# The low weight's matmul on 130 columns instead of 260 in a two-layer decoder

**Trace summary.** The page is one execution under the profiler, slowest core; times in us unless marked ns, Lnnn a source line. Parts: engine busy times, 40 slices in busy tenths (PEclk is TensorE's granted clock), DMA queues, the critical chain, the costliest instruction groups (busy, mean ns, idle before and its releaser), DMA issues.

```text
span 429.2 us, 7603 instructions; the slowest of 8 cores (414.6 to 429.2 us)
## 1 busy us (share of the span) xinstructions
PE 395.0 (92%) x3048; PEld 376.1 (88%) x3048; DVE 317.1 (74%) x455; ACT 251.8 (59%) x366; POOL 171.4 (40%) x135
## 2 busy tenths in 40 slices
PE   0699989699799999999799999999997999999997
PEld 0598867489799999999799999999997999999885
DVE  2785676948577787777896647897696887889981
ACT  3467366666466566575655434656753867778840
POOL 2218664534556666766211116785565000000000
PEclk9999995569999999999888888888888888899999
DMA  7999400445556787777799826776757699999931
GB/s 179 303 340 332 169 2 2 143 153 197 187 186 238 273 250 250 268 243 267 247 315 312 257 102 240 240 251 217 274 197 253 250 306 324 331 301 319 341 126 49
DMA packets 14434, 99.04 MB, mean 231 GB/s; under 512 B 1728, under 2 KB 1856, under 8 KB 2752
## 3 DMA queue, kind: packets, MB, share of 16 engines
q1 hardware_dynamic: 14400, 98.56, 67.9%
HBM read 98.03 MB, written 0.52 MB: 230 GB/s over the span
## 4 chain that ended last, share of the span: by engine, by line
PE 58%; POOL 22%; DVE 10%; issue 4%; ACT 3%; DMA 3%; SPq 0%; POOLq 0%; DVEq 0%; ACTq 0%
PE PS L554 15%; PE PS L309 15%; POOL SUM L1095 13%; PE PS L323 13%; PE PS L574 7%; POOL XSQ L1106 4%; PE PS L297 3%; DMA X<-in_x 3%; DVE SUM L946 2%; ACT SG L586 2%; POOL XSQ L1030 2%; DVE A L963 1%; DVE WR L764 1%; PE PS L448 1%; DVE PR L885 1%
## 5 line engine op out<-in xcount | busy, mean ns | idle before, releaser
L764 DVE TENSOR_TENSOR WR<-STG,WR 128x2048 fp32r<-128x2048 f32 x91 | 211.1, 2327 | 2.3 <-ACT WR L586 2.3
L586 ACT ACTIVATE WR<-STG 128x2048 fp32r<-128x2048 f32 (+1 forms) x93 | 175.7, 1892 | 21.5 <-DMA STG<-in_weights 10.5
L309 PE MATMUL PS<-H,WR 128*128 128x260 f32 (+1 forms) x1216 | 157.7, 292 | 0.3 <-ACT VTOK L586 0.3
L309 PEld LDWEIGHTS PS<-H,WR 128*128 128x128 f32 x1216 | 153.7, 198 | 2.3 <-issue 1.7
L1095 POOL TENSOR_TENSOR SUM<-SUM,RSB 128x260 f32<-128x260 f32 x30 | 76.5, 2551 | 41.3 <-DVE SUM L946 34.6
L554 PE MATMUL PS<-WR,H 128*128 128x256 f32 x528 | 71.6, 302 | 0.3 <-DVE H L775 0.3
L554 PEld LDWEIGHTS PS<-WR,H 128*128 128x128 f32 x528 | 70.2, 212 | 0.5 <-DVE H L775 0.5
L323 PE MATMUL PS<-A,WR 128*128 128x260 f32 (+1 forms) x480 | 65.3, 304 | 2.9 <-DVE A L953 2.8
L323 PEld LDWEIGHTS PS<-A,WR 128*128 128x128 f32 x480 | 64.5, 216 | 3.5 <-DVE A L953 3.2
L1030 POOL TENSOR_TENSOR XSQ<-X 128x130 f32<-128x130 f32 (+2 forms) x32 | 15.3, 488 | 65.0 <-DVE X L937 55.4
L574 PE MATMUL PS<-WR,A 128*128 128x512 f32 x132 | 31.0, 396 | 0.0
(11 more groups left out here) (102 smaller groups left out, 331.4 us busy)
## 6 DMA issues: line engine op xcount, KB each, us to landing
STG<-in_weights SPq DMA_DIRECT2D x91, 1024.0 KB, 6.3
X<-in_x SPq DMA_DIRECT2D x2, 516.0 KB, 8.2
STG<-in_weights SPq DMA_DIRECT2D x2, 512.0 KB, 10.2
out_x<-XT SPq DMA_DIRECT2D x2, 256.0 KB, 2.1
CONST<-in_constants SPq DMA_DIRECT2D x1, 322.0 KB, 14.1
POSI<-in_positions SPq DMA_DIRECT2D x1, 129.0 KB, 13.7
GT<-in_params SPq DMA_DIRECT2D x1, 45.5 KB, 2.0
```

What stands on the lines that cost most here:

```text
L309: i = mm(PS[:, bank, 0:n], WR[:, p % RING, w, c:c + P], H[:, :, k, tok], start=(k == 0 and w == 0), stop=(k == KT - 1 and w == 1))
L586: return nc.scalar.activation(dst, src, f, **kw)
L764: tt(WR[:, p % RING, 1, :], STG[:, p % STAGES, :], WR[:, p % RING, 0, :].bitcast(F32), ALU.subtract).then_inc(w_split, 1)
```

**Timings so far.**

| What | Value |
|---|---|
| time, median of 3 runs | 421.23 us (419.63 to 434.92) |
| span of the profiled execution, slowest core (core 1) | 429.2 us |
| span of the same execution on core 5 | 414.8 us |
| TensorE busy, core 1 | 395.0 us (92%) |
| VectorE, ScalarE, GpSimd busy, core 1 | 317.1, 251.8, 171.4 us |
| HBM read | 98.03 MB, 230 GB/s over the span |
| matmuls of `product` (line 309) and of `down_part` (line 323), core 1 | 1,216 and 480 records, 157.7 and 65.3 us |

**Task.**

```python
h = rms_norm(x, mix_norm[0]);  x = x + swa_sink_attention(h, ...)     # layer 0: sliding-window attention
h = rms_norm(x, ffn_norm[0]);  x = x + swiglu_ffn(h, ...)             # (silu(h Wg) * (h Wu)) Wd, 1024 -> 2816 -> 1024
h = rms_norm(x, mix_norm[1]);  x = x + short_conv_mixer(h, ...)       # layer 1: (B * conv3(C * U)) Wout
h = rms_norm(x, ffn_norm[1]);  x = x + swiglu_ffn(h, ...)
```

**Modification.** The high weight still multiplies the high and the low half of the operand. The low weight multiplies the high half alone (130 columns, or 128 for the own tokens), so the product of low with low is left out. In each accumulation the order is: high, low for the first block, and low, high for the others, so that the last matmul covers both halves. Loads, splits, semaphores and everything behind PSUM stay as they are.

```diff
         def product(p, bank, col, tok, fresh=None, rows=range(KT)):
 
-            n = 2 * width(tok)
+            n = width(tok)
             for k in rows:
                 if fresh is not None:
                     pe.wait_ge(n_lo, KT * fresh + k + 1)
-                for w in range(2):
-                    c = k * 256 + col
-                    i = mm(PS[:, bank, 0:n], WR[:, p % RING, w, c:c + P], H[:, :, k, tok],
-                           start=(k == 0 and w == 0), stop=(k == KT - 1 and w == 1))
+                c = k * 256 + col
+                if k == 0:
+                    mm(PS[:, bank, 0:2 * n], WR[:, p % RING, 0, c:c + P], H[:, :, k, tok], start=True, stop=False)
+                i = mm(PS[:, bank, 0:n], WR[:, p % RING, 1, c:c + P], H[:, 0, k, tok], start=False, stop=False,
+                       skip_group_check=True)
+                if k:
+                    i = mm(PS[:, bank, 0:2 * n], WR[:, p % RING, 0, c:c + P], H[:, :, k, tok], start=False, stop=(k == KT - 1))
             return i
...
-                for w in range(2):
-                    i = mm(PS[:, sums.banks[m % 3], 0:2 * n], WR[:, p % RING, w, c:c + P], operand(k),
-                           start=(k == 0 and w == 0), stop=(k == sums.kt - 1 and w == 1))
+                both = operand(k)
+                if k == 0:
+                    mm(PS[:, sums.banks[m % 3], 0:2 * n], WR[:, p % RING, 0, c:c + P], both, start=True, stop=False)
+                i = mm(PS[:, sums.banks[m % 3], 0:n], WR[:, p % RING, 1, c:c + P], both[:, 0, :], start=False, stop=False,
+                       skip_group_check=True)
+                if k:
+                    i = mm(PS[:, sums.banks[m % 3], 0:2 * n], WR[:, p % RING, 0, c:c + P], both, start=False,
+                           stop=(k == sums.kt - 1))
```

**Effect.** Change in run time: +0.61%.

The kernel takes 422.86 us after the change (median of 6 runs, 422.0 to 423.61) and 423.78 us before (median of 6, 419.63 to 451.0). In some executions some of the cores show a lower granted clock and take some 10 us longer or more, as in three of the six of the kernel before, so times are compared without these and stages on cores that are free of that. The ratio of after to before is then 1.0061, with a 95% interval of 1.0041 to 1.0081: no gain, and about 2.6 us of loss.

A forecast was written before the change was run, and what follows sets the result against it. The prediction took the first gate-up as bound by a POOL wait chain, the first down stage by TensorE, with the convolution's products on the chain; +24, +19, +15, +12 and +5 summed to +75, giving 496 us, range 465 to 512.

The forecast's parts named there:

- the narrow product falls to the price of plain f32, about four cycles a column, 217 ns: In each changed pair, the 130-column matmul would take about 217 ns in place of 108, so a pair takes 325 ns.
- +24: First gate-up: 16 pairs a tile take 5.2 us, above the 4.10 us loop; 22 x 1.1 us gives +24 us.
- +19: First down stage: 176 pairs at the higher narrow price cost +19 us.
- +15: Convolution's products: 192 pairs take 62.4 us for about 47, +15 us.
- +12: Attention's output and the convolution's output: 64 pairs each, +12 us together.
- +5 us: The queries' 64 pairs, partly under other work, cost +5 us.
- The other outcome that the prediction named: 130 columns take 54 ns: gate-up unchanged, first down gains up to 9 us, whole about 410 us; chance of faster 0.15.
- the piece of 37.89 us on the chain: First down stage, bound by TensorE: 352 matmuls of 260 columns in 37.89 us, 108 ns each, one column per cycle.
- The first gate-up is not bound by TensorE: First gate-up: its chain of waits has a 2.69 us POOL product returning every 4.10 us, and no matmul.
- priced as TensorE's: Convolution's products: 40.48 us on the chain, priced by 192 pairs of matmuls, 62.4 us for about 47.

**Why the prediction was wrong.**

I predicted 496 us, slower by 75 us; the kernel stayed within 1%, slower by 0.6%.

**The main cause of what was measured: the weight load, not the columns, fills the time beside a narrow matmul.** Each matmul brings its own load of 128x128 weights. A load takes about 108 ns at 2.4 GHz and runs under the one matmul just ahead of it. A wide matmul (260 columns) keeps TensorE for 120 ns, which hid the load; a narrow one (130 columns) streams in 60 ns, and then the next, wide matmul waits for its weights. So from one wide matmul to the next, a pair, it takes 232 ns in place of 240: about 109 beside the narrow one and 122 beside the wide one. When the high weight's load was cut to 64 of 128 columns, the pair fell to 184 ns and the first down stage from 46.7 to 39.4 us; when the low weight's load was cut instead, which lies under the wide matmul, nothing moved (231 ns). Why 260 columns take 120 ns, and not the 108 ns of one column per cycle, no run shows; the load is not the reason, since they took as long with half of it.

**The step that failed: "the narrow product falls to the price of plain f32, about four cycles a column, 217 ns".** There is no such penalty here. The matmul behind a narrow one starts 60 ns after it, which is about one column per cycle (54 ns) and not four. The neighbour from which the price was taken was badly chosen: the plain f32 product is issued as two instructions, the fp32r product as one, at 258 columns as at 130. All terms of the sum (+24, +19, +15, +12, +5 us) hung on this one price and fell with it.

**The other outcome that the prediction named, 130 columns at one per cycle, had the column price about right (54 ns, measured 60) and its gain wrong.** It gave the first down stage up to 9 us and the whole 410 us; the stage's matmuls gained 176 pairs x 8 ns = 1.4 us. What both lacked was the load as a term. The window of the first down stage that the prediction rested on hinted at it: weight loads busy 37.63 of 37.80 us, beside matmuls busy 37.80. Where two units are both full, relieving one gains little. The Trainium skill, "Perfetto Trace Analysis", section "Identifying the Most-Contended Engine", advises to judge how near TensorE is to its limit not by the busy share of its matmuls but by that of its weight loads and by MFU (the share of its peak arithmetic that the kernel does). By the loads' share the stage was full, and the trace agrees: 232 ns and not the 180 ns that streaming takes (60 and 120 ns). The share is a hint and not a price, though: the record of a load lasts 188 ns and the next starts 120 ns after it, so the records overlap, while the load itself needed 108 of the 120 ns.

**A count was read wrongly on the way.** I divided the piece of 37.89 us on the chain by 352 matmuls and got 108 ns, taking 40 records for missing. None is missing: all 352 are in the trace, in 45.5 us with a gap of 3.1 us, at a median of 120 ns from start to start; the piece of the chain held 312 of them. (The 480 records that I gave for this line of code leave out 128 of attention's output, which stand in a group of their own.) With the true 120 ns beside the load's 108, a narrow matmul could gain 12 ns at most and not 54; it gained about 8 ns a pair.

**"The first gate-up is not bound by TensorE" was right.** The product on GpSimd (POOL) returned every 4.11 us after the change as before, with no matmul on the chain of waits, and the stage took 91.6 us for 91.9. Without the low weight's matmul at all it still took 88.3 us on a core whose span was 409.9 us. So the largest changed stage had some 3 us to gain at most. The convolution's input products, which I had priced as TensorE's, did not get shorter either with half of the matmuls gone (49.2 us at a granted clock of 0.93, against 45.6 us at 1.00).

**Where the small loss came from.** On core 5 the convolution's input products gained 1.5 us (192 pairs x 8 ns), and four other stages lost: attention's output 2.4, first down 1.2, convolution's output 0.7, second gate-up 1.6 us. In the first down stage 1.4 us were won by the pitch, and a stretch of 6.8 us at half clock, which began in the gap of 3.49 us between two matmuls, cost more: with the gap filled by extra matmuls that stretch was gone and the stage took 44.4 us in place of 46.7, and 45.5 us before the change. Attention's output ran at a mean clock of 0.73 in place of 0.83, and the first 14 us of the second gate-up, where nothing was changed, at 0.75 in place of 0.88; on cores where the latter kept 0.88 the stage took 70.6 us, as before. That the clock is the cause was tried for the first down stage alone.

**What to carry to other kernels.**

Price a matmul with its own weights as a slot: the longer of its streaming (here 60 ns for 130 columns, 120 ns for 260) and the load of the next matmul's weights (here 108 ns for 128 columns); cutting columns below the load buys nothing, while a short load under the short matmul does. Read the weight load's busy share beside the matmul's before counting on either, and count how many matmuls a piece of the chain holds before dividing by the program's number. And ask of a stage first whether TensorE is on its chain at all: here the largest changed stage was a loop through GpSimd.

**What the runs showed of the hardware.**

- The load's time goes by the weights' columns: under a narrow matmul a load of 128 columns took 108 ns and one of 64 columns 59 ns at 2.4 GHz. The Trainium skill, "TensorE: Matmul & The Clock Gate", section "LDWEIGHTS (loading the stationary operand)", gives columns / 1.2, in ns, which for 128 is 107: the trace agrees at full clock. At half clock it does not: a load under a narrow matmul took 211 ns there, twice as long, with 130 columns as with 66, so the load slows with the clock.
- A matmul's record can contain its wait for weights: the same 260 columns were recorded with 283 ns before, 0.33 us behind a narrow matmul with a full load, and 0.28 us again behind a narrow matmul with a half load.
- With less to stream the clock stayed low although TensorE was busy nearly all the time. On every core, with 130 columns and with 66, the granted clock fell to 0.50 during the attention. With 130 columns it was back at 1.00 at 96 to 102 us, and the first down stage ran at 1.00 but for 6.8 us. With 66 columns for the low weight it stayed at 0.50 until 458 to 467 us on all eight cores (on core 1 from 60 to 466 us), though the matmuls of the first down stage followed each other without a gap (busy 75.70 of 75.70 us), and the kernel took 567.87 us. It was run once, and what kept the clock down was not tried. A change that only removes columns thus cost a third more here.
